# Attention of a hybrid decoder layer with row-half scores, weighted probabilities and stationary values, and 1 MB weight transfers in its channel stage

### What does this kernel compute?

```python
proj = (rms_norm(x, gain) * (1 + sc_a) + sh_a) @ w_in        # split into pooling, GLA and NSA columns
pool_out, gla_out = ...                                      # two other head groups
# sparse attention: 16 heads of 64, 4 key/value groups; sc, ss, sw are score arrays of three branches,
# each with its own keys and values, an ALiBi penalty slope * distance, and its own softmax
p_c, p_s, p_w = softmax(sc), softmax(ss), softmax(sw)        # compressed, selected, window
o = g0 * (p_c @ v_cmp) + g1 * (p_s @ v_slc) + g2 * (p_w @ v_win)     # g: sigmoid gates per token and head
x = x + g_a * (concat(pool_out, gla_out, o) @ w_out)
gate_h, up_h = split(modulate(rms_norm(x, gain_f)) @ w_ffn_in)
x = x + g_f * ((silu(gate_h) * up_h) @ w_ffn_out)            # channel stage, hidden width 5632
```

### What was edited?

Attention:
- The two score products of a pair of heads, on rows 0 to 63 and 64 to 127 of the array, are issued one behind the other, and pairs alternate between two pairs of PSUM banks.
- The bias rows are made by GpSimd ahead of time.
- Each probability row is multiplied by gate over denominator before it is transposed (`weigh_probs`; the compressed branch too), instead of the results after it (`combine`).
- The values are the stationary operand and the transposed probabilities the moving one, 256 columns for two pairs of heads at once. The results come out by channel, the selected and the compressed branch summed in rows 0 to 63, the window branch in rows 64 to 127; no product with `fold` is left. ScalarE copies the window half, VectorE adds the two (`mix_group`).
- Attention starts with slab `ATT` instead of `ATT + 4`; its steps, one for each branch of a pair, run beside one slab each, as before.

Channel stage: the host lays two slabs side by side, and one transfer of 1 MB with rows of 8 KB brings both; the ring has 32 slots instead of 33.

```diff
-RAW_IN, RAW_Q, RAW_OUT, RAW_FFN = 6, 14, 16, 33
+RAW_IN, RAW_Q, RAW_OUT, RAW_FFN = 6, 14, 16, 32
...
-                    sp.wait_ge(nsa_mixed, 2)
-                sp.dma_start(raw[slot][:, :], wstream[s * P:(s + 1) * P, :]).then_inc(raw_landed[slot], 16)
+                    sp.wait_ge(nsa_mixed, G)
+                if s < FB:
+                    sp.dma_start(raw[slot][:, :], wstream[s * P:(s + 1) * P, :]).then_inc(raw_landed[slot], 16)
+                    return
+                sp.dma_start(raw_pair[slot][:, :], wstream[(s - 1) * P:(s + 1) * P, :].rearrange(
+                    "(p a) w -> p (a w)", a=2)).then_inc(raw_landed[slot], 16)
...
+            for p in range(PAIRS):
+                if p >= 2:
+                    pool.wait_ge(s_saved, 2 * p - 2)
+                nc.gpsimd.tensor_scalar(biasT[:, p % 2, :], tab[:, C_DIST:C_DIST + S],
+                                        vec[:, V_SLOPE + p:V_SLOPE + p + 1], None, ALU.mult).then_inc(bias_ready, 1)
...
+            def pair_ready(s):
+
+                slot, _, fill = RAW_RING[s | 1]
+                if s % 2 == 0:
+                    pe.wait_ge(raw_landed[slot], 16 * fill)
+                return raw_pair[slot][:, s % 2 * W:(s % 2 + 1) * W]
...
-            def scores(n):
-
-                p, b = n // 2, n % 2
-                half = slice(b * DH, (b + 1) * DH)
-                if n >= 2:
-                    pe.wait_ge(s_saved, n - 1)
-                mm(ps[:, 4 + b, :], qT[half, 2 * p:2 * p + 2, :].rearrange("p h q -> p (h q)"), kTg[half, p // 2, :],
-                   start=True, stop=True).then_inc(s_psum, 1)
+            def scores(p):
+
+                if p == 1:
+                    pe.wait_ge(*after("g_silu", 1))
+                elif p >= 2:
+                    pe.wait_ge(s_saved, 2 * p - 2)
+                for b in range(2):
+                    half = slice(b * DH, (b + 1) * DH)
+                    mm(ps[:, score_bank(p, b), :], qT[half, 2 * p:2 * p + 2, :].rearrange("p h q -> p (h q)"),
+                       kTg[half, p // 2, :], start=True, stop=True).then_inc(s_psum, 1)
...
+            def values(g):
+
+                pe.wait_ge(pt_saved, 4 * g + 4)
+                if g == 0:
                     pe.wait_ge(*after("cpt_saved", 1))
+                else:
+                    pe.wait_ge(nsa_mixed, g)
+                col, v_cols = g % 2 * 256, slice((G + g) * DH, (G + g + 1) * DH)
                 for c in range(T):
...
-                ins.then_inc(pt_psum, 1)
-
-            def values(n):
-                p, b = n // 2, n % 2
-                pe.wait_ge(pt_saved, n + 1)
...
-                for c in range(T):
-                    ins = mm(ps[:, 7, col:col + DH], pT[:, n % 2, c * P:(c + 1) * P], kv_tok[b][:, c, v_cols],
-                             start=c == 0, stop=c == T - 1)
+                    for b in range(2):
+                        mm(ps[b * DH:(b + 1) * DH, 7, col:col + 256], kv_tok[b][:, c, v_cols], pT[:, g % 2, b, c, :],
+                           start=c == 0, stop=b == 1 and c == T - 1)
+                for p in (2 * g, 2 * g + 1):
+                    a, r, at_p = p // 4, p % 4, col + p % 2 * P
+                    ins = mm(ps[0:DH, 7, at_p:at_p + P], bd[:, a, r * DH:(r + 1) * DH], pcT[:, a, :], start=False,
+                             stop=p % 2 == 1)
                 ins.then_inc(pv_done, 1)
 
-            def fold_values(a):
-
-                pe.wait_ge(o_ready, 4 * a + 4)
-                for j in range(4):
-                    ins = mm(ps[:, 7, j * OWN:(j + 1) * OWN], o2[:, 4 * a + j, :], fold, start=True, stop=True)
-                ins.then_inc(of_psum, 1)
-
             def attention_step(i):
 
-                if i < 2 * PAIRS:
-                    scores(i)
-                if 1 <= i <= 2 * PAIRS:
-                    turn_probs(i - 1)
-                if i in (PAIRS + 2, 2 * PAIRS + 2):
-                    fold_values(i // PAIRS - 1)
-                if 2 <= i <= 2 * PAIRS + 1:
-                    values(i - 2)
+                if i % 2 == 0 and i < 2 * PAIRS:
+                    scores(i // 2)
+                if 3 <= i < 2 * PAIRS + 3:
+                    turn_probs(i - 3)
+                if i % 4 == 3 and 7 <= i < 4 * G + 7:
+                    values((i - 7) // 4)
...
+            def weigh_probs(n):
+
+                p, b = n // 2, n % 2
+                part = slice(1 + b, 2 + b)
+                dve.wait_ge(p_ready, n + 1)
+                own(V.reciprocal(coef[:, p, part], den[:, p, part]))
+                TS(probs[:, n % 4, :], probs[:, n % 4, :], coef[:, p, part], gd[:, p, part], ALU.mult,
+                   ALU.mult).then_inc(p_weighed, 1)
+
+            def mix_group(g):
+
+                dve.wait_ge(half_saved, g + 1)
+                dve.wait_ge(pv_done, g + 1)
+                slc = ps[0:DH, 7, g % 2 * 256:g % 2 * 256 + 256].rearrange("p (n h q) -> p n h q", n=2, h=2)
+                win = half_o[0:DH, :].rearrange("p (n h q) -> p n h q", n=2, h=2)
+                for h in range(2):
+                    ins = TT(mix[h * DH:(h + 1) * DH, 8 + 2 * g:10 + 2 * g, :], slc[:, :, h, :], win[:, :, h, :], ALU.add)
+                ins.then_inc(nsa_mixed, 1)
...
-                i = s - ATT - 4
-                if i >= 4 and i % 2 == 0 and (i - 4) // 2 < PAIRS:
-                    combine((i - 4) // 2)
+                i = s - ATT
                 if 0 <= i < 2 * PAIRS:
                     soft_scores(i)
+                if 1 <= i <= 2 * PAIRS:
+                    weigh_probs(i - 1)
+                if i % 4 == 0 and 8 <= i < 4 * G + 8:
+                    mix_group((i - 8) // 4)
...
+    stream[FB:] = stream[FB:].reshape(-1, 2, P, W).transpose(0, 2, 1, 3).reshape(SLABS - FB, P, W)
```

More of the change, by code:

```diff
@@ L90 @@
 RAW_RING = ring_table()
+assert FB % 2 == 0 and all(RAW_RING[s + 1][0] == RAW_RING[s][0] + 1 for s in range(FB, SLABS, 2))
 def split_slot(s):
@@ L181 @@
         ("st_psum", 1), ("o_psum", 1), ("pool_d", 1), ("pool_y", 1), ("k_psum", 4),
-        ("qT_psum", 2), ("cs_psum", 1), ("gla_psum", 1), ("cpt_psum", 1), ("cpv_done", 1),
+        ("qT_psum", 2), ("cs_psum", 1), ("gla_psum", 1), ("cpt_psum", 1),
         ("x1_psum", 2), ("x1_summed", 1), ("y_psum", 2),
@@ L188 @@
         ("og_std", 1), ("pool_ds", 1), ("pool_mixed", 1), ("k_std", 1), ("c_std", 1), ("k_saved", 4), ("nq_sq", 1),
-        ("nq_std", 1), ("bd_saved", 2), ("kcT_saved", 1), ("qT_saved", 2), ("cp_ready", 1), ("g_silu", 1),
-        ("gla_mixed", 1), ("cpt_saved", 1), ("oc_saved", 1), ("o_rows", 2), ("x1_sq", 2), ("f_std", 1),
+        ("nq_std", 1), ("bd_saved", 2), ("kcT_saved", 1), ("qT_saved", 2), ("g_silu", 1), ("cp_ready", 1),
+        ("gla_mixed", 1), ("cpt_saved", 1), ("o_rows", 2), ("x1_sq", 2), ("f_std", 1),
     ),
@@ L195 @@
         ("k_var", 1), ("kn_ready", 2), ("c_var", 1), ("kc_normed", 1), ("nq_var", 1),
-        ("qn_ready", 1), ("cs_ready", 1), ("gla_done", 1), ("x1_ready", 2), ("f_var", 1),
+        ("qn_ready", 1), ("cs_ready", 1), ("gla_done", 1), ("cp_weighed", 1), ("x1_ready", 2), ("f_var", 1),
         ("f_ready", 2), ("y_ready", 2),
@@ L213, in at @@
             return nc.alloc_sbuf_tensor_at(name, shape, dt, offset=offset)
+        raw_base = place[0]
         raw = [at(f"raw{i}", [P, W]) for i in range(RAW_IN)]
@@ L249, in layer_kernel, with pair_place @@
         kn = at("kn", [P, T, G, 2, DH], F32, xb + 24 * KB)
+        def pair_place(n):
+            first = n - 1
+            if first < 12:
+                return raw_base + first * 4 * KB
+            if first < RAW_Q:
+                return hm_base + 24 * KB
+            if first < RAW_OUT:
+                return hm_base + 12 * KB
+            if first < RAW_OUT + 8:
+                return xb + (first - RAW_OUT) * 4 * KB
+            return mod_base + (first - RAW_OUT - 8) * 4 * KB if first < RAW_OUT + 14 else hm_base
         keep, place[0] = place[0], xb
[L251 to L254, removed]
+        biasT, probs, pT = at("biasT", [P, 2, S]), at("probs", [P, 4, S]), at("pT", [P, 2, 2, T, 2 * P])
+        pc, pcT, half_o = at("pc", [P, PAIRS, NCMP]), at("pcT", [P, 2, P]), at("half_o", [P, 2 * P])
         assert place[0] <= xb + 32 * KB
@@ L259, in layer_kernel @@
         raw += [at(f"raw{i}", [P, W], F32, hm_base + (i - RAW_OUT - 14) * 4 * KB) for i in range(RAW_OUT + 14, RAW_FFN)]
+        raw_pair = {n: at(f"pair{n}", [P, 2 * W], F32, pair_place(n)) for n in range(1, RAW_FFN, 2)}
         rb = place[0]
@@ L335, in layer_kernel @@
             "act_own dve_own mod_steps zeroed sq_ready sq_summed x_scaled acol_ready hm_full hm_lo")
[L336 to L339, removed]
+        own_copied, c_gt, c_hid, c_hsaved, c_out, bias_ready, s_psum, s_saved, p_ready, p_weighed = sems(
+            "own_copied c_gt c_hid c_hsaved c_out bias_ready s_psum s_saved p_ready p_weighed")
+        pt_psum, pt_saved, pv_done, half_saved, nsa_mixed = sems("pt_psum pt_saved pv_done half_saved nsa_mixed")
```

(123 more changed lines are left out.)

### Where does the old version spend its time?

How to read it: one execution, slowest core, us unless ns; L and a number is a source line. 1 busy time by engine, 2 the same in 40 slices (tenths; PEclk the granted TensorE clock), 3 DMA queues, 4 the chain that set the end, 5 groups by cost and what they waited for, 6 DMA issues and landing times.

```text
span 974.7 us, 8126 instructions; the slowest of 8 cores (964.0 to 974.7 us)
## 1 busy us (share of the span) xinstructions
PE 721.3 (74%) x2990; PEld 350.9 (36%) x2990; DVE 413.4 (42%) x774; ACT 176.8 (18%) x296; POOL 4.2 (0%) x10
## 2 busy tenths in 40 slices
PE   2477779999998667155799889677676676766675
PEld 1344446788786434034345343111111111111111
DVE  3699897897689761753477530000000000000001
ACT  5323234531141220104233111000000000000000
POOL 0000001000000000000000000000000000000000
PEclk9999899997999897567699879999999999999999
DMA  8999999989899999989988999999999999999996
GB/s 267 332 326 333 326 328 320 302 252 286 238 333 323 330 325 331 332 298 312 280 268 279 301 335 325 336 327 337 324 338 320 337 330 327 336 328 336 323 334 240
DMA packets 83128, 305.85 MB, mean 314 GB/s; under 512 B 9233, under 2 KB 9489, under 8 KB 82065
## 3 DMA queue, kind: packets, MB, share of 16 engines
q1 hardware_dynamic: 83090, 305.34, 96.2%
HBM read 304.78 MB, written 0.52 MB: 313 GB/s over the span
## 4 chain that ended last, share of the span: by engine, by line
DMA 61%; PE 24%; DVE 8%; issue 3%; SPq 3%; ACT 1%; DVEq 0%; ACTq 0%
DMA raw<-in_wstream 39%; DMA modw<-in_mstream 22%; PE ps L455 8%; PE ps L467 7%; DVE modw L1194 4%; PE ps L651 2%; SPq L372 1%; PE ps L676 1%; PE ps L551 1%; DVE wlo L1179 1%; PE ps L661 1%; PE ps L518 1%; SPq L380 1%; PE ps L884 1%; DVE xs L1295 0%
## 5 line engine op out<-in xcount | busy, mean ns | idle before, releaser
L455 PE MATMUL ps<-raw,u_own 128*64 128x512 f32 x704 | 187.1, 626 | 77.4 <-DMA raw<-in_wstream 74.4
L1454 DVE TENSOR_TENSOR hT<-gs,ps 128x256 f32<-128x256 f32 x11 | 4.6, 421 | 370.6 <-ACT gs L994 370.6
L1194 DVE CUSTOM_DVE_ANT_0 modw<-modw,silu_c,vec 128x1024 f32<-128x1024 f32 x96 | 122.2, 1282 | 66.0 <-DMA modw<-in_mstream 65.1
L1194 DVE CUSTOM_DVE_ANT_0 modw<-modw,silu_c,msum 128x1024 f32<-128x1024 f32 x96 | 122.4, 1281 | 38.0 <-DMA modw<-in_mstream 37.5
L455 PE MATMUL ps<-raw,hT 128*64 128x512 f32 x352 | 94.3, 616 | 34.1 <-DMA raw<-in_wstream 33.5
L455 PEld LDWEIGHTS ps<-raw,u_own 128*64 128x64 f32 x704 | 38.9, 137 | 223.7 <-DMA raw<-in_wstream 201.6
L467 PE MATMUL ps<-whi,hmH 128*128 128x512 f32 x208 | 88.5, 426 | 18.3 <-DVE wlo L1179 18.3
L467 PE MATMUL ps<-wlo,hmH 128*128 128x512 f32 x208 | 84.5, 406 | 0.0
L467 PE MATMUL ps<-whi,hmL 128*128 128x512 f32 x208 | 84.5, 406 | 0.0
L467 PE MATMUL ps<-hmH,whi 128*128 128x512 f32 x96 | 42.0, 437 | 39.4 <-DVE hmL L1489 39.4
L989 ACT ACTIVATE gu_tok<-ps 128x512 f32<-128x512 f32 x11 | 6.6, 597 | 335.8 <-PE ps L455 335.8
(11 more groups left out here) (228 smaller groups left out, 588.6 us busy)
## 6 DMA issues: line engine op xcount, KB each, us to landing
raw<-in_wstream SPq DMA_DIRECT2D x368, 512.0 KB, 18.7
modw<-in_mstream SPq DMA_DIRECT2D x192, 512.0 KB, 11.4
xT<-in_xt SPq DMA_DIRECT2D x4, 1024.0 KB, 14.3
w1s<-in_w SPq DMA_DIRECT2D x4, 1024.0 KB, 17.9
tab<-in_tabs SPq DMA_DIRECT2D x1, 900.0 KB, 6.6
narrow_w<-in_narrow SPq DMA_DIRECT2D x1, 512.0 KB, 22.9
x1T<-in_x_own SPq DMA_DIRECT2D x1, 512.0 KB, 9.1
out_y<-x1T SPq DMA_DIRECT2D x2, 256.0 KB, 2.0
```

The costliest lines, as they stand in the source:

```text
L455: ins = mm(ps[a * OWN:(a + 1) * OWN, bank, 0:cols], x, w[:, a * cols:(a + 1) * cols], start=first, stop=last)
L1194: V.tensor_tensor_reduce(out=w, in0=w, in1=silu_c[:, half * W:(half + 1) * W], scale=1.0, scalar=msum[:, column] if half else vec[:, V_B + ...
```

### How long did it take before?

| | |
|---|---|
| time, median of 3 | 967.63 us |
| profiled execution: time, span of its slowest core | 976.93 us, 974.7 us |
| spans of the cores | 964.0 to 974.7 us |
| TensorE busy | 721.3 us (74%) |
| VectorE, ScalarE, GpSimd busy | 413.4, 176.8, 4.2 us |
| moved by DMA | 305.85 MB, mean 314 GB/s |
| chain that ended last: DMA, TensorE, VectorE | 61%, 24%, 8% |
| transfers of `raw` slabs | 368 of 512 KB, median 18.7 us from issue to landing |

### Did it help?

The edit saved 1.7% of the run time.

The changed kernel takes 950.83 us (median of 4 runs, 949.61 to 951.16) against 967.51 us before: a ratio of 0.9827, 95% interval 0.9813 to 0.9841, or 16.7 us less. That lies in the range given (950 to 967 us), but the gain is more than twice the forecast 7 us. Times here are medians of all runs, while ratios, and the gains worked out from them, leave out the slow runs (some per cent longer, with a lower clock on one die), so that the two can differ by a microsecond or two.

A forecast was written before the change was run, and what follows sets the result against it. The prediction took the kernel to be bound by its loads, with time to win where DMA engines idle or by a higher rate. Sum: 967.6 - 6 - 2 + 1 = 960.6 us; it predicted 960 us, between 950 and 967 us.

The forecast's parts named there:

- The feared other way: Attention: the weighing pass, waiting for ScalarE's exponential, stretches VectorE's step to 4 us; 16 steps lose 8 us, about 975 us.
- The term that failed most: Channel stage: 8 KB rows gain 2 us, for half as many completions, at a rate no higher than with 4 KB.
- The second term: Attention: 6 of the 7.5 us of DMA idle time regained, by a step of about 2.9 us and an earlier start.
- The third term: End of the kernel: 1 us lost for two slabs behind the last landing.

### Why was the prediction too small?

The change made the kernel 16.7 us faster (ratio 0.9827); 7 us were forecast. The main cause of the measured gain is that the kernel waits for loads nearly everywhere, and the change raised what the DMA engines moved in two places. In attention the cores moved 330 instead of 303 GB/s, since TensorE no longer holds the loads back: the new attention alone made the kernel 8.5 us faster (ratio 0.9912; medians 957.47 and 964.72 us). In the channel stage the rate with 8 KB rows is 341 instead of 331 to 333 GB/s: on one chip the changed kernel, with its queue kept as short as before, took 948.51 us, and with rows of 4 KB in the same 1 MB transfers 957.37 us.

**What was right.** The loads set the channel stage. TensorE set the step of attention at 3.49 us, over the 3.17 us that the loads of a step need. Two score products on separate row halves take 1.13 us together, where one took 1.12 us. TensorE's instructions in a step fell to 2.9 us as forecast. With the two products issued apart again the cores moved 14 GB/s less over 125 us, some 5 us; but that came mostly from five cores whose granted clock was at its lower level, 0.50, while at full clock the step took 3.19 us, hardly more than its loads. The feared other way, that the weighing pass would hold VectorE at 4 us a step, did not come: with it VectorE was busy for at most 23.5 of 25 us (core 1, 475 to 500 us), and from 475 us on the DMA engines had no pause.

**The term that failed most: 2 us for the 8 KB rows.** It was taken from one window of 15 us on one core, in which three transfers of compression weights, which have such rows, were under way, and which showed 330 GB/s, no more than the channel stage. Three transfers are at most 3 of the 5 MB that such a window moves; 2.5% on three fifths is 5 GB/s. The same window on core 0 showed 318 GB/s, and windows of 5 us on the core first read went from 319 to 349 GB/s with the engines full. So an effect of this size could not be seen there, and the row was read as "no gain". Measured, the rows are worth about 9 us when they are taken out of the changed kernel (957.37 against 948.51 us); put alone into the kernel before, with the larger transfers, they gave 5.7 us (interval 3 to 8). The mechanism given for the 2 us, half as many completions, is wrong as well: transfers of 1 MB with rows of 4 KB have the fewer completions and stay at 333 GB/s. The Trainium skill (Perfetto Trace Analysis, DMA Optimizations) advises a kernel bound by DMA to batch small transfers into larger ones, for example from 2 KB to 4 or 8 KB. The trace agrees in direction for the rows, with 2.5% more between 4 and 8 KB, and shows nothing gained by the size of a whole transfer.

**The second term: 6 us for attention, where 8.5 were gained.** The idle time was counted by the busy share of the DMA engines, 0.88, 0.89, 0.95 and 0.98 in four windows of 25 us, which gives 7.5 us. The same rows had the rates beside it, 278, 282, 296 and 319 GB/s. Against 331 they say 25 x (53 + 49 + 35 + 12) / 331 = 11.3 us. That was the slowest core; the mean of all eight gives 5.3 us by the share (0.93, 0.91, 0.96, 0.99) and 8.2 us by the rates (297, 286, 301 and 336 GB/s). Either way the share hides a third of the loss. The new attention alone moved 3.0 MB more between 450 and 575 us, which is 9 us.

**The third term: 1 us lost, because two slabs instead of one are still to be multiplied behind the last landing.** In the last 24 us of each core's span the cores moved 4.6 MB in the mean, and 5.2 MB in the kernel before. The difference is 1.8 us at 341 GB/s, so this term was small as forecast, if anything too small; single cores scatter from 4.0 to 6.0 MB.

**What the earlier start is worth.** The forecast did not separate it. With attention put back by four slabs the cores moved 324 instead of 330 GB/s from 450 to 575 us, some 2 us. The time of that run was too scattered to say more.

**What stays open.** Why longer rows are faster was not shown, for example whether it is the reading of 8 KB in one piece from HBM or the number of packets that an engine handles. The longer rows come with fewer packets, 64118 against 81014. A kernel that would tell them apart, reading 8 KB of neighbouring rows in packets of 4 KB, was not tried. The two parts alone sum to 1.5% and the whole gave 1.7%; the intervals do not tell whether they help each other.

### What carries over to other kernels?

Where loads set the time, count what a stretch loses by bytes against the full rate, not by the busy share, and price a stage's work by whether it lasts longer than the loads that pass in it, at the clock that the stage is granted. The length of the rows that a transfer reads is worth a layout on the host even from 4 to 8 KB, while a larger transfer with the same rows brought nothing once the queue was full. Before a window is read as showing no effect, ask what share of its bytes had the property, and how much windows of that length scatter between the cores.

### What did the runs show of the hardware that was not expected?

**The rate depends on row length even above 4 KB.** With every engine busy, 8 cores each moved 331 to 333 GB/s with rows of 4 KB, in transfers of 512 KB or of 1 MB, and 339 to 342 GB/s with rows of 8 KB, with a short or a deep queue (landing after 16.8 or 33.4 us). The Trainium skill (HBM Reference, Specifications) puts the share of one core at about 358 GB/s with both cores of a pair streaming. The runs agree with that in the mean: in no window of 25 us read here did the cores move over 348 GB/s on average. It is no ceiling for one core: with one score product a step, core 3 moved 367 GB/s from 450 to 475 us, while the seven others moved 243 to 306.

**At the end few DMA engines are still busy.** The changed kernel's last windows on core 7, and the last waits of TensorE:

```profile
925.00:930.00 5.00, 3.19 (x16) 0.97 (x16) 0.00 (x0) 0.00 (x0) 0.00 (x0) 1.00 0.99 342
930.00:935.00 5.00, 2.87 (x14) 0.61 (x12) 0.00 (x0) 0.00 (x0) 0.00 (x0) 1.00 0.75 265
935.00:940.00 5.00, 3.95 (x18) 1.04 (x20) 0.00 (x0) 0.60 (x1) 0.00 (x0) 1.00 0.10 43
...
937.35 1.94 PE L493 MATMUL ps<-pair,hT 128*64 128x512 f32 x8 [0.54 <-DMA pair<-in_wstream]
939.80 1.08 PE L493 MATMUL ps<-pair,hT 128*64 128x512 f32 x4 [0.52 <-DMA pair<-in_wstream]
```

From 935 to 940 us a tenth of the 16 engines is busy, one or two of them, and TensorE still waits some 0.5 us each for the last two transfers. So the last transfers land when most engines have long finished. Which engines lag, and why, the rows do not show, nor what an even end would save. The kernel before has such an end too, over a shorter time: on core 1 the share was 0.96 from 960 to 965 us and 0.10, with 40 GB/s, from 965 to 970 us.

**GpSimd slows VectorE's weighing.** Core 7 of the changed kernel:

```profile
489.91 1.56 POOL L465 TENSOR_SCALAR biasT<-tab,vec 128x512 f32<-128x512 f32 x1 [4.39 <-DVE mneg L1418]
489.93 0.95 DVE L1428 TENSOR_SCALAR probs<-probs,coef,gd 128x512 f32<-128x512 f32 x1
...
492.80 0.55 DVE L1428 TENSOR_SCALAR probs<-probs,coef,gd 128x512 f32<-128x512 f32 x1
```

The same operation takes 0.95 us beside the bias row on GpSimd and 0.55 us without it, in all six and all ten cases on this core. The Trainium skill (SBUF — State Buffer, Who interferes with whom) describes a port pair that the two engines share, and says that where VectorE runs in a mode that takes it, whichever engine issues second is blocked for the whole instruction of the first. Whether VectorE ran in such a mode, the trace does not tell. The trace shows the slowing but not that length: VectorE ended at 490.88 us, GpSimd at 491.47 us. It cost nothing here, since VectorE did not set the step.
